# Encoder block on 8 cores: LayerNorm statistics summed in float32 beside the GLU, z stored ahead of y, last conv woven with v pieces

### Which function is being tuned?

```python
u = rms_norm(h, norm_mix_g)                       # h: (S=4096, D=1024) of one batch element
proj = u @ w_in                                   # conv_a, conv_gate | q | k | v | gate logits
z = conv_a * sigmoid(conv_gate)                   # GLU, 1024 channels
z = depthwise_conv(z, conv_dw_w, conv_dw_b)       # centred, width 31: this is y in the kernel
z = silu(layer_norm(z, conv_ln_g, conv_ln_b))     # mean and variance over the 1024 channels
conv_out = z @ w_conv_out
...                                               # windowed attention on q, k, v -> attn_out
merged = sigmoid(gA) * conv_out + sigmoid(gB) * attn_out
h = h + merged @ w_out
...                                               # conv FFN and the final RMSNorm
```

### What does the change do?

The matmuls over y and its square are replaced. Beside each GLU tile from the 14th on, ScalarE squares one pair of octets of y into float32 and VectorE adds y and its square into two float32 accumulators (128 x 512). After the last pair, VectorE folds them to 128 x 256 and splits each into a high and a low bfloat16 part; the statistics of a tile are then 8 matmuls of 256 columns with a 128 x 16 selector. For tiles 1 to 7 the subtraction of the mean moves from VectorE to GpSimd, which no longer squares y. z's second half is stored ahead of y's; 9 v pieces (before: 6) follow the last GLU tile, and the conv of chunk 7 alternates with 8 more. Chunks 0 to 6 of y for tiles 0 and 1 are loaded ahead, chunk 7 later from GpSimd's queue, and the queue of SyncE no longer waits for y's last stores. The conv taps come in 8 loads into 3 buffers, and GLU weights are asked for 8 builds earlier.

```diff
-            onesb = sb(st, "onesb", [128, 128], BF16)
+            acc1 = sb(st, "acc1", [128, 2, NM], F32)
+            acc2 = sb(st, "acc2", [128, 2, NM], F32)
+            ysq = [sb(st, "ysq%d" % i, [128, 2, NM], F32) for i in range(2)]
+            self_ = sb(st, "self", [128, NPH], F32)
+            sel = sb(st, "sel", [128, NPH], BF16)
...
-                wt = sb(stB, "wt", [128, NOCT * 48], BF16)
+                NWT = 3
+                wt = [sb(stB, "wt%d" % i, [128, 16 * 48], BF16) for i in range(NWT)]
...
-            ysq = sb(st, "ysq", [128, 8, 512], BF16)
+            tot = [t[:, 0, :] for t in (acc1, acc2)]
+            tot_hi = [t.bitcast(BF16)[:, 0, 0:NM] for t in ysq]
+            tot_lo = [t.bitcast(BF16)[:, 1, 0:NM] for t in ysq]
...
                     z_store(c, 0)
                     if c >= 1:
                         y_store(c - 1, 0)
+                    z_store(c, 1)
+                    if c >= 1:
                         y_store(c - 1, 1)
-                    z_store(c, 1)
                     zp_load(c)
-                for k in range(NVA, NVA + 6):
+                for k in range(NVA, NVA + 3):
                     v_store(k)
-                y_store(7, 0)
-                y_store(7, 1)
                 for h in range(2):
-                    e.wait_ge(d_yo[h], 128)
+                    e.wait_ge(d_yo[h], 112)
                 for tt in range(2):
-                    e.dma_start(out=yt[tt][:], in_=y_tile(tt)).then_inc(d_yt[tt], 16)
-                for k in range(NVA + 6, NV):
+                    e.dma_start(out=yt[tt][:, 0:7], in_=dap(y_scr, tt * 512, [[S_LEN, 128], [128 * S_LEN, 7], [1, 512]])
+                                ).then_inc(d_yt[tt], 16)
+                for k in range(NVA + 3, NVA + 9):
+                    v_store(k)
+                for half in range(2):
+                    for k in range(NVA + 9 + 4 * half, NVA + 13 + 4 * half):
+                        v_store(k)
+                    y_store(7, half)
+                for k in range(NVA + 17, NV):
...
+                        if tt == 0:
+                            e.wait_ge(v_sub, 8)
+                        else:
+                            e.wait_ge(p_sub, 8 * tt)
                         e.dma_start(out=yt[tt % 2][:], in_=y_tile(tt + 2)).then_inc(d_yt[tt % 2], 16)
...
+                def load_taps(c):
+                    if c >= NWT:
+                        e.wait_ge(p_w, 16 * (c - NWT + 1))
+                    e.dma_start(out=wt[c % NWT][:], in_=w_ct_d[:, c * 768:(c + 1) * 768]).then_inc(d_wt[c % NWT], 16)
...
+                    e.wait_ge(d_wt[c % NWT], 16 * (c // NWT + 1))
                     for G in range(16 * c, 16 * c + 16):
+                        if G % 16 == 8 and c + 2 < 8:
+                            load_glu(c + 2)
                         if G % 16 == 12 and 1 <= c < 5:
...
                 for c in range(8):
                     build(c)
-                    if c + 2 < 8:
-                        load_glu(c + 2)
+                    if c + NWT < 8:
+                        load_taps(c + NWT)
                 e.dma_start(out=wqk0[:, 0], in_=w_q_d[0]).then_inc(d_wq[0], 16)
                 e.dma_start(out=wqk0[:, 1], in_=w_k_d[0]).then_inc(d_wk[0], 16)
-                for tt in range(8):
-                    b = tt % 2
-                    e.wait_ge(d_yt[b], 16 * (tt // 2 + 1))
-                    if tt >= 1:
-                        e.wait_ge(t_q, tt)
-                    e.tensor_tensor(out=ysq[:], in0=yt[b][:], in1=yt[b][:], op=ALU.mult).then_inc(p_ysq, 1)
+                for h in range(2):
+                    e.wait_ge(d_yo[h], 128)
+                for tt in range(2):
+                    e.dma_start(out=yt[tt][:, 7], in_=dap(y_scr, 896 * S_LEN + tt * 512, [[S_LEN, 128], [1, 512]])
+                                ).then_inc(d_yt0[tt], 16)
+                for tt in range(1, 8):
+                    e.wait_ge(d_yt[tt % 2], 16 * (tt // 2 + 1))
+                    if tt < 2:
+                        e.wait_ge(d_yt0[tt], 16)
+                    e.wait_ge(v_mean, tt + 1)
+                    for c in range(8):
+                        m = 8 * tt + c
+                        e.wait_ge(a_silu, m - NTN + 1)
+                        e.tensor_tensor(out=tn[m % NTN][:], in0=yt[tt % 2][:, c, :], in1=mean[:],
+                                        op=ALU.subtract).then_inc(p_sub, 1)
...
                 def stats(tt):
-                    b = tt % 2
-                    e.wait_ge(d_yt[b], 16 * (tt // 2 + 1))
-                    if tt >= 1:
+                    def over_rows(bk, k):
+                        ins = None
+                        for i in range(2):
+                            p = 2 * tt + i
+                            for t in range(2):
+                                ins = e.matmul(ps[:, bk * 512 + i * NM:bk * 512 + (i + 1) * NM],
+                                               lhsT=cap(sel[:, p:p + 1], [[0, 128]]), rhs=(tot_hi[k], tot_lo[k])[t],
+                                               start=(t == 0), stop=(t == 1), skip_group_check=True)
+                        return ins
+                    if tt == 0:
+                        e.wait_ge(v_tot, 6)
+                        e.wait_ge(a_y, 64)
+                    else:
                         e.wait_ge(v_mean, tt)
-                    mm_chain(e, bank(M_), [(onesb[:], yt[b][:, c, :]) for c in range(8)]).then_inc(t_m, 1)
-                    e.wait_ge(p_ysq, tt + 1)
+                    over_rows(M_, 0).then_inc(t_m, 1)
                     if tt >= 1:
                         e.wait_ge(v_var, tt)
-                    mm_chain(e, bank(Q_), [(onesb[:], ysq[:, c, :]) for c in range(8)]).then_inc(t_q, 1)
+                    over_rows(Q_, 1).then_inc(t_q, 1)
...
-                for k in range(NVA, NVA + 6):
+                for k in range(NVA, NVA + 9):
                     v_piece(k)
                 for pair in range(8):
                     conv(7, pair)
-                for k in range(NVA + 6, NVA + 16):
+                    v_piece(NVA + 9 + pair)
+                for k in range(NVA + 17, NVA + 19):
                     v_piece(k)
                 stats(0)
-                for k in range(NVA + 16, NVA + 22):
+                for k in range(NVA + 19, NV):
                     v_piece(k)
                 stats(1)
-                for k in range(NVA + 22, NV):
...
+                        e.wait_ge(v_acc, 8 * (c - 1) + 4 * half + 4)
...
+                def y_square(c, pair):
+                    P, half = 8 * c + pair, pair // 4
+                    e.wait_ge(a_y, P + 1)
+                    if P >= 2:
+                        e.wait_ge(v_acc, P - 1)
+                    o = 2 * (pair % 4)
+                    e.activation(out=ysq[P % 2][:], in_=yo[half][:, o:o + 2, :], func=AF.Square).then_inc(a_ysq, 1)
...
+                        if n >= 13:
+                            y_square((n - 13) // 8, (n - 13) % 8)
+                for k in range(9):
+                    if on_act(NVA + k):
+                        v_evict(NVA + k)
+                    if k < 5:
+                        y_square(6, 3 + k)
                 for pair in range(8):
                     conv_evict(7, pair)
-                for k in (NVA + 7, NVA + 10, NVA + 13):
-                    v_evict(k)
+                    if pair >= 1:
+                        y_square(7, pair - 1)
+                    if on_act(NVA + 9 + pair):
+                        v_evict(NVA + 9 + pair)
+                y_square(7, 7)
+                v_evict(NVA + 19)
                 ln_rstd(0)
-                for k in (NVA + 16, NVA + 19):
-                    v_evict(k)
+                v_evict(NVA + 22)
                 silu(0)
-                v_evict(NVA + 22)
                 ln_rstd(1)
...
+                    if tt == 1:
+                        e.wait_ge(v_sub, 8)
+                    elif tt >= 2:
+                        e.wait_ge(p_sub, 8 * (tt - 1))
                     if tt >= 1:
-                        e.wait_ge(v_sub, 8 * tt)
...
-                def sub(tt, c):
-                    m = 8 * tt + c
+                def sub(c):
                     if c == 0:
-                        e.wait_ge(d_yt[tt % 2], 16 * (tt // 2 + 1))
-                        e.wait_ge(v_mean, tt + 1)
-                    if m >= NTN:
-                        e.wait_ge(a_silu, m - NTN + 1)
-                    e.tensor_tensor(out=tn[m % NTN][:], in0=yt[tt % 2][:, c, :], in1=mean[:],
-                                    op=ALU.subtract).then_inc(v_sub, 1)
+                        e.wait_ge(d_yt[0], 16)
+                        e.wait_ge(v_mean, 1)
+                    if c == 7:
+                        e.wait_ge(d_yt0[0], 16)
+                    e.tensor_tensor(out=tn[c][:], in0=yt[0][:, c, :], in1=mean[:], op=ALU.subtract).then_inc(v_sub, 1)
+                def y_sums(P):
+                    c, pair = P // 8, P % 8
+                    o = 2 * (pair % 4)
```

(110 more changed lines are left out.)

### What does the profiler show before the change?

One profiled execution on the slowest core, in us unless ns is written; L12 is line 12 of the kernel. 1 busy time (PEld: TensorE's weight loads), 2 busy tenths in 40 slices (PEclk: granted clock), 3 DMA queues, 4 the chain that ended last, 5 costly groups with the idle time before them and its releaser, 6 DMA issues.

```text
span 2523.6 us, 39519 instructions; the slowest of 8 cores (2512.3 to 2523.6 us)
## 1 busy us (share of the span) xinstructions
PE 2407.4 (95%) x12678; PEld 1147.7 (45%) x12678; DVE 1376.3 (55%) x2099; ACT 1049.3 (42%) x1647; POOL 700.6 (28%) x726
## 2 busy tenths in 40 slices
PE   6999999699999989898989999999999999999998
PEld 3544455344444545454534444444444444444443
DVE  4541111376643666666644444778777887832222
ACT  2212333255553565656552222555555555521111
POOL 4422444322202030303053332244443334300000
PEclk9999999899999999999989999999999999999999
DMA  8743663422213222222175654222332122254552
GB/s 203 195 122 92 142 144 99 117 63 67 65 41 59 35 59 37 57 36 57 43 161 149 171 163 126 59 68 67 84 81 62 51 61 65 73 187 159 192 190 102
DMA packets 180375, 252.82 MB, mean 100 GB/s; under 512 B 57040, under 2 KB 137040, under 8 KB 175952
## 3 DMA queue, kind: packets, MB, share of 16 engines
q1 hardware_dynamic: 161936, 208.35, 27.1%
q0 software_dynamic: 18240, 41.95, 10.7%
HBM read 196.79 MB, written 95.42 MB: 116 GB/s over the span
## 4 chain that ended last, share of the span: by engine, by line
PE 48%; issue 7%; ACT 6%; DVE 6%; POOL 2%; ACTq 0%; DVEq 0%; POOLq 0%
PE ps L37 43%; ACT cv L1502 3%; PE ps L960 3%; DVE cv L1510 2%; DVE ca L1510 2%; POOL ab L1426 2%; PE ps L943 1%; ACT ca L1490 1%; POOL at L872 1%; PE ps L127 1%; DVE c0v L1510 1%; PE ps L938 0%; ACT rl L1019 0%; ACT pT L1037 0%; DVE ca L1550 0%
## 5 line engine op out<-in xcount | busy, mean ns | idle before, releaser
L37 PE MATMUL ps<-t_uT,wuv 128*128 128x512 bf16 x1408 | 332.4, 379 | 3.1 <-DVE cv L1510 0.7
L37 PE MATMUL ps<-t_uT,wua 128*128 128x512 bf16 x1408 | 332.6, 379 | 0.7 <-DVE hT L1310 0.7
L1426 POOL TENSOR_TENSOR ab<-sa,cv 128x512 bf16<-128x512 f32 x154 | 195.9, 1272 | 370.6 <-DVE cv L1510 304.8
L37 PE MATMUL ps<-wd,actt 128*128 128x512 bf16 x1280 | 289.6, 382 | 3.3 <-DVE ca L1510 3.3
L1510 DVE SCALAR_TENSOR_TENSOR cv<-ps,t_vecs,cv 128x512 f32<-128x512 f32 (+1 forms) x352 | 218.2, 661 | 125.8 <-ACT cv L1502 125.8
L1510 DVE SCALAR_TENSOR_TENSOR ca<-ps,t_vecs,ca 128x512 f32<-128x512 f32 (+1 forms) x352 | 216.9, 657 | 0.3 <-ACT ca L1490 0.3
L37 PEld LDWEIGHTS ps<-t_uT,wuv 128*128 128x128 bf16 x1408 | 134.1, 97 | 180.6 <-issue 29.5
L37 PEld LDWEIGHTS ps<-t_uT,wua 128*128 128x128 bf16 x1408 | 137.6, 98 | 166.6 <-issue 0.9
L1465 ACT ACTIVATE sa<-ca 128x512 f32<-128x512 f32 x154 | 97.1, 631 | 267.2 <-DVE ca L1510 137.0
L37 PEld LDWEIGHTS ps<-wd,actt 128*128 128x128 bf16 x1280 | 125.8, 98 | 156.7 <-issue 7.6
L37 PE MATMUL ps<-t_wv,t_uT 128*128 128x512 bf16 x768 | 177.9, 388 | 18.0 <-DVE t_vt L629 12.7
(11 more groups left out here) (152 smaller groups left out, 3605.7 us busy)
## 6 DMA issues: line engine op xcount, KB each, us to landing
act_scr<-ab SPq DMA_DIRECT2D x20, 1024.0 KB, 4.3
t_xt<-x SPq DMA_DIRECT2D x32, 512.0 KB, 6.4
xt<-x SPq DMA_DIRECT2D x32, 512.0 KB, 4.8
h_scr<-hT SPq DMA_DIRECT2D x32, 512.0 KB, 5.4
ht<-h_scr SPq DMA_DIRECT2D x32, 512.0 KB, 3.6
out<-ot SPq DMA_DIRECT2D x32, 512.0 KB, 2.7
v_scr<-t_vt SPq DMA_DIRECT2D x96, 128.0 KB
vb<-v_scr SPq DMA_DIRECT2D x12, 1024.0 KB, 6.8
```

Source lines behind the costliest of these rows:

```text
L37: ins = e.matmul(out, lhsT=l, rhs=m, start=(i == 0), stop=(i == n - 1))
L1426: e.tensor_tensor(out=ab[b][:, tt * 512:(tt + 1) * 512], in0=sa[k % NSA][:], in1=buf(n, cv, c0v)[:], op=ALU.mult).then_inc(p_ab, 1)
```

### What were the times without the change?

| what | value |
|---|---|
| the three timed runs | 2523.84, 2755.82, 2976.77 us |
| the profiled execution: its own time, its span | 2525.16 us, 2523.6 us |
| spans of the 8 cores | 2512.3 to 2523.6 us |
| granted TensorE clock, mean of each core | 0.983 to 0.987 of full speed |
| PE busy, whole span | 2407.4 us (95%) |
| VectorE, ScalarE, GpSimd busy, whole span | 1376.3, 1049.3, 700.6 us |
| 260 to 460 us (GLU): PE busy, granted clock | 190.62 of 200 us; 1.00 to 420 us, 0.91 after it |
| 460 to 480 us: PE busy, granted clock | 10.65 of 20 us, 0.84 |
| 480 to 500 us: PE busy, granted clock | 16.89 of 20 us, 0.90 |
| 600 to 760 us (gate A, conv_out): PE busy, granted clock | 155.24 of 160 us, 1.00 |

### What happened to the run time?

The kernel now needs 1.3% less time.

| | us |
|---|---|
| before, undisturbed executions | 2522.5 to 2523.8 |
| after, median of all six executions (lowest) | 2491.8 (2491.0) |
| after, undisturbed executions | 2491.0 to 2491.8 |
| ratio after to before, with its 95% interval | 0.9866 (0.9830 to 0.9901) |
| spans of the 8 cores after | 2483.1 to 2490.3 |

The kernel became faster by 1.3%, clear of the measurement. Some executions of either kernel run some per cent longer with a lower clock on one die or both; the comparisons here leave them out. The timelines of all 8 cores give four marks: the first GLU chain, the first v piece after the GLU, the first gate A chain, the first q/k chain. The table has the median of the 8 cores for each stretch between them; "passage" is from the first late v piece to gate A.

What follows compares the result with a forecast made beforehand. The prediction took PE to set the pace, busy 155 of 160 us in the gate and conv_out tiles. Its sum was 2525 - 19.6 - 15 - 3 + 9 = about 2496, less 3 for weight loads: 2493 us, range 2476 to 2516.

Steps and rivals of the forecast that it cites:

- longer waits over the later tiles: Gate and conv_out tiles after the first: the wait for gate A stays, less PE work covers SiLU; 2 us added.
- eviction waits: GLU to statistics: PE waited 12.7 us for v pieces whose buffers were held by stores queued behind y's loads.
- Columns: Statistics of 8 tiles: 3.45 us of PE matmuls a tile become about 1.0 us, saving 19.6 us on PE's path.
- The passage: GLU to statistics: nine pieces, z ahead of y and a freed queue remove about 15 of 17.7 us of waits.
- Clock: Around the pause at the passage: granted clock of 0.84 to 0.91 should recover, saving 3 us more.
- New waits: Totals, SiLU and gate: fewer v pieces and about ten short steps add 7 us; later tiles add 2 us.
- Subtraction no longer blocked: Statistics to SiLU: without GpSimd's 7.01 us square beside the first subtraction, the chain shortens by 6 us.
- Weight loads: Earlier weight loads may give 3 us more, taking the forecast from about 2496 to 2493 us.
- The other side: GLU: GpSimd's builds hold VectorE's sums, delaying z 1.5 us in 32 tiles; 48 us lost, 2541 us; no separate chance.
- The last step: Whole kernel: chances given as faster by over 2% 0.08, within 2% 0.88, slower by over 2% 0.04.

### Why the time came out where it was forecast, and which steps missed

The forecast was 2493 us, a sum of -32 us, with 0.88 on a move within 2%; measured were 2491.8 us and a ratio of 0.9866 (0.9830 to 0.9901). The main cause of the gain is work and waiting taken from TensorE (PE), which sets the pace in this stage: with the old number of matmul columns put back alone the kernel took 2508.2 us, 16.4 us more, and with the old order at the passage put back alone (y stored ahead of z, six v pieces, the conv in one block, y loaded whole and late) 2501.1 us, 9 us more. The GLU stage is 3.9 us shorter, of which 1.4 us are already in those 9. Together that is 28 of some 31 us. These are single steps back from the changed kernel, and not exact shares: beside the old order the gate stage took 238.7 us, 16.4 less than before, so there the columns won more than the 11.0 us they win beside the new one.

The total was met in part by luck. For the passage and the gate stage together the terms gave -28.6 us and the traces -30.2; for the GLU stage -3 and -3.9; for the rest of the kernel nothing and +3.8. Errors of both signs cancel in that. The steps that failed are these: 2 us of longer waits over the later tiles, which were 0; all 12.7 us of eviction waits put down to one cause, where there were two, and a gain of 15 us taken from the slowest core, where the median core had 9.6; and the stretches behind this stage, put at nothing, which took 3.1 us more. Term by term:

- **Columns (forecast 19.6 us).** The mechanism was right and the gross size near: a tile's statistics fell from 3.45 to 0.87 us, 8 x 2.58 = 20.6 us. Net, the kernel got 16.4 us for them, since in tile 0 part of it turned into a wait for gate A. The rival, that tiles got shorter because VectorE lost its subtractions, is out: with these back on VectorE the kernel took 2490.8 us and the gate stage the same 245.1 us. With the columns alone back a steady tile took 32.42 us, as before (32.41 us), so the square that GpSimd no longer makes is worth nothing there either.
- **The passage (15 of 17.7 us of waits).** On the slowest cores the waits of PE for VectorE's evictions and for z went from 17.7 to 3.3 us; at the median of the eight cores they went from 12.2 to 2.6. Undoing the order cost 14.4 us at the passage, with what the lower clock and smaller waits added. The stated cause, v buffers held by stores queued behind the loads of y, is right for 9.35 of the 12.7 us: in the kernel before, VectorE stood 12.83 us until a v piece was stored, and that store was issued behind the loads. The other two waits, 2.26 and 1.12 us, are of evictions behind the subtraction that took 6.92 us beside GpSimd's square, and they went with the square. With the loads of y late again in the changed kernel the passage grew by 4.1 us, by yet another path: VectorE's next eviction stood behind a subtraction that waited 9.92 us for y. What the nine pieces and what the weaving carries was not tried apart.
- **Clock (3 us).** Over 425 to 520 us the granted clock of the eight cores was 0.91 to 0.96 before and 0.96 to 0.98 after. As an estimate, the rise of the mean from 0.94 to 0.96 over these 95 us is 2 us. It did not recover fully: on all eight cores it is lower after the new wait of 4.17 us, on three also after the wait at 452 us. With the first of these waits gone (two sigmoids of gate A ahead of tile 1's logarithm) it was 0.98 to 1.00.
- **New waits (7 us, and 2 us more over the later tiles).** The 7 us are right and their bulk is one wait: moving tile 1's logarithm and exponential behind the first two sigmoids shortened the gate stage by 6.1 us, and 0.8 us at the totals and 0.3 us at SiLU complete them. The 2 us over the later tiles, where less work of PE was to cover the SiLU block, are a step that failed: the wait there stayed at 1.17 us a tile and each tile got shorter by the full 2.58 us. That wait hangs on the last conv_out of the tile before, through the product, the statistics on VectorE, the logarithm and a table load. Statistics matmuls ahead of that conv_out don't change it: with 2.59 us of them put back it was 1.17 us too.
- **Subtraction no longer blocked (6 us off the chain to SiLU).** Right: the first subtraction fell from 6.92 to 0.68 us, and from the first statistics matmul to the end of SiLU it took 24.0 us before (486.75 to 510.78) and 17.2 us after (474.70 to 491.87), 6.9 us less, of which 1.3 lie ahead of the subtraction. The Trainium skill, SBUF — State Buffer, "Who interferes with whom", calls the port pair that VectorE and GpSimd share an exclusive lock, for which a VectorE instruction with two SBUF inputs contends with a GpSimd instruction that reads SBUF. The trace of before agrees: the subtraction beside a 7.01 us square took 6.92 us, where one alone took 0.67.
- **Weight loads (3 us).** The GLU stage is 3.9 us shorter; of its waits for weights, 2.8 and 0.5 us in the profiled core before, none is left. That is read from the traces; no kernel with the late weight loads put back was run.
- **The other side (VectorE's sums held by GpSimd's builds until z is late, 2541 us).** The holding is real, the price is not. Additions took 0.98 and 0.90 us in the mean instead of 0.68, five of them 3.5 us in the profiled core (one stands below, beside four builds), and a build 0.98 us in the mean instead of 0.82. But PE has no wait for z in the GLU stage. The price also took 32 tiles with convs where the kernel has 28 (four in each of seven chunks), so by its own terms it was 42 us and not 48.

```profile
262.33 3.17 POOL L380 TENSOR_TENSOR t_wr<-t_wt,t_mask 128x384 bf16<-128x384 bf16 x4
262.52 3.53 DVE L727 TENSOR_TENSOR t_acc<-t_acc,t_yo 128x512 f32<-128x512 f32 x1
```

- **Not in the sum at all:** the stretches after this stage took 3.1 us more (1758.1 against 1754.9 us), 1757.7 to 1758.8 us in five of the six variants of the changed kernel and 1755.4 us in the one with two sigmoids of gate A ahead of tile 1's logarithm; their code is the same. The granted clock shows where most of it lies: from 800 to 900 us behind the first q/k chain it was 1.00 on all cores before and 0.98 on all after, and in the first 100 us 0.984 and 0.975 in the mean; with those sigmoids first the two were 0.992 and 0.986. As an estimate, 2.0 + 0.9 = 2.9 us. Why the clock is granted otherwise there stays open.

The last step failed too as a statement about the result: a sum of -1.3% was summarised as most likely "within 2%", which reads as no difference, while the measured interval lies wholly under 1. The terms said faster; the stretches that carry them repeat within a few microseconds, so a gain of 30 us was already clear of noise.

### What carries over to other kernels?

Price a change stretch by stretch: where one engine runs without gaps, each column taken from it is time won, and relief for an engine that still idles 0.36 us between two products is worth nothing. When filler work between two dependent steps is used up earlier, ask what the fillers covered later: here the order won 14.4 us and gave back 6.4 us, because the chain from statistics to gate no longer had v pieces above it. Here that chain on ScalarE could be moved behind the sigmoids that PE waits for, and 6.1 us came back.

### What did the runs show of the hardware?

- A wait of PE of 4.17 us was followed by a chain of 8 matmuls at the lower clock level (granted 0.52; 3.51 us instead of 1.89, a mean spacing of 0.41 instead of 0.22 us). After waits of 1.17 us the chains ran at 1.89 us. So this wait cost more than itself: removing it won 6.1 us. Of two waits of nearly the same length one was followed by a lower clock and one was not: 8 matmuls took 2.42 us after 2.00 us of waiting in the changed kernel, and 1.89 us after 2.26 us in the kernel before.
- A table switch on ScalarE cost 1.31 us from the end of one function to the start of the next (495.92 to 497.23 us in the changed kernel). The Trainium skill, ScalarE: Activation LUTs, "What ACT_TABLE_LOAD costs", gives about 1.28 us for the load and about 1.38 us for a drain, 2.66 us together. The load agrees; the second part doesn't show between these activations, and the measurement decides.
- An extra switch of tables can be free: the kernel that takes the first two sigmoids ahead of tile 1's logarithm has one more and is the fastest of all, 2484.0 us.
